# A decoder block on eight cores: one exponential for the decayed queries, states scaled on GpSimd, two steps moved to VectorE, a new phase order, and fewer waits ahead of the down projection

## The chip, the cores and the metric

The kernel runs on all 8 cores of one Trainium2 chip. Each core takes half of one of four sequences (four segments of 512 rows with two rows of halo) and runs the same program on its own data. The metric is the device time of the slowest core, in microseconds, from the start of the execution to its end. The cores exchange nothing.

## The reference

One decoder block. Heads of forgetting attention and heads of HGRN2 (a recurrence with a decay per channel, in chunks of 64 tokens) mix the tokens in parallel; then come a cross attention to a memory and a gated feed-forward with a convolution over three tokens, each with a residual and a layer norm:

```
mix = concat(forgetting_attention(q, k, v, log_f), silu(g) * rms_norm(hgrn2(q, k, v, log_f))) @ w_out
x   = layer_norm(ALPHA * x + mix)
x   = layer_norm(ALPHA * x + cross_attention(x, mem))
u   = conv3(x @ w_up) + b;  a, g = split(u)
x   = layer_norm(ALPHA * x + (silu(g) * a) @ w_down)
```

For one chunk of HGRN2, with `cum` the sum of the log decays within the chunk:

```
o_intra   = (qc, kc with exp(cum_t - cum_s), causal) @ vc
o_inter   = (qc * exp(cum)) @ state
k_dec     = kc * exp(last - cum)
new_state = exp(last) * state + k_dec^T @ vc
```

## The kernel before

The program has two parts. `mix` computes both mixers of a core; `post` all that follows: the out projection with layer norm 1, the memory attention with layer norm 2, the up projection with the convolution, and the down projection with layer norm 3.

**The mixers.** There are 16 query blocks n, four passes (p = n // 4, two attention heads and one HGRN2 head each) of four blocks (j = n % 4) of 512 query tokens, each with its 1024 tokens of keys and values. Attention goes in steps: block n has 8 j + 8 steps of 128 keys, 320 in all. A step is three phases: S (scores on TensorE into banks 0 to 3), E (two exponentials on ScalarE, `act_exps`) and V (values on TensorE into banks 4 and 5). Everything else is spread between the steps: the projections (k, vi, q, f, qr, g), and the HGRN2 chain of block n. That chain is: log decays by four passes of ScalarE over 1024 columns (s1 to s4); their sums `sum` on VectorE (R3); differences to the end of a chunk (tails, R2) and to its middle, token 31 (mids, R4); exponentials of these on ScalarE (tail_e; e_neg into En; e_pos into Ea, and Ec of R3 itself; ends into el, the decay of a whole chunk); decayed keys on GpSimd (kd), turned by TensorE (T) and copied to SBUF (T_d); keys and queries relative to the middle (ktl, qt) and queries relative to the chunk's start (qe); scores within chunks (sc, sc_d); state sums (st, st_o) and the ten states Sal one after another on VectorE (st_d); their bf16 copies Sbf on GpSimd (sb, three pieces); the output o, from the scores and from Sbf with qe; then o_d (copy to osb), square (osq), ss (sum of squares on TensorE), ss_d, comb, eu, gain, and the product with the gate on GpSimd (mixed).

**What sets the order.** Each engine runs its instructions in the order of the program, and that order is a table: `TABLE` gives each phase of a block a time in steps, `timetable()` sorts all phases by it, and each engine's function goes through the sorted plan and issues those phases that it owns. The same table sets which of the two banks 6 and 7 each result of TensorE uses; `take` makes TensorE wait there until the result before it in that bank has been read. Before the change `TABLE` has 12 entries, and passes 1 and 2 share four of them.

**The down projection.** The up projection runs over 22 feature tiles i and five column blocks j of 411 columns. For each, ScalarE and VectorE do the convolution in three buffers TA and TG, ScalarE the silu, and GpSimd writes the product into H and signals `gated`. The down projection goes over 16 row tiles of 128 rows, two halves each, with 22 matmuls over H and WD per half. GpSimd's queue issues the loads of WD too, one per feature tile at j = 2, and SP's queue the loads of the residual and the stores of the result.

## Time and profile before

| | us |
|---|---|
| median of three runs | 1413.1 (1412.65 to 1414.61) |
| the profiled execution's own time | 1415.7 |
| its span, first to last instruction, on the slowest core (core 2) | 1414.2 |
| spans of the eight cores | 1397.4 to 1414.2 |
| mixers end, first matmul of the out projection (core 2) | 685.73 |
| first down matmul (core 2) | 1251.42 |

A span is what the profile's rows lie in; the execution's own time has 1.5 us around it. Busy time of an engine is the time in which it ran an instruction; a row's idle time is that just before the instructions of its group, with the instruction that ended it. The granted clock is 1.00 at TensorE's upper level of 2.4 GHz and 0.5 at its lower of 1.2 GHz; a window shows the mean. A window's row has its start and end, its length, then for each engine the busy us and in brackets the number of instructions, in the order TensorE matmuls (PE), TensorE weight loads (PEld), VectorE (DVE), ScalarE (ACT), GpSimd (POOL) where the row doesn't name them, then the mean granted clock, the busy share of the DMA engines and their GB/s.

### The profile page before, as it was taken

The numbers are of one execution on the slowest core, as the hardware profiler recorded it, in microseconds if no ns is written. First come the engines' busy times: TensorE is split into PE (matmuls) and PEld (weight loads), VectorE is DVE, ScalarE is ACT, GpSimd is POOL, SyncE is SP. The second block draws the span as 40 slices with busy tenths as digits, with TensorE's granted clock in tenths as the row PEclk, the third lists the DMA queues.
The fourth block names the chain that finished last, engine by engine and source line by source line (L and its number), as shares of the span: only waits on it lengthen the run. The fifth ranks groups of instructions, "written<-read, shape, count | busy, mean of one in ns | idle before, by whom it ended". The sixth has DMA issues, their size and how long they took to land.

```text
span 1414.2 us, 33832 instructions; the slowest of 8 cores (1397.4 to 1414.2 us)
## 1 busy us (share of the span) xinstructions
PE 1324.0 (94%) x10709; PEld 758.9 (54%) x10709; DVE 893.0 (63%) x1743; ACT 928.5 (66%) x1601; POOL 325.7 (23%) x372
## 2 busy tenths in 40 slices
PE   2899999999999999999699998999999999989997
PEld 1566656656655666555355553445555555534443
DVE  1666664676557746753387546988888888834434
ACT  0278886998989997999376554886666666621111
POOL 1212141223211411211111000015444545410000
PEclk9899999999999999996699999999999999999999
DMA  9481312622351515120576331333333333313232
GB/s 144 69 149 32 62 32 50 128 45 44 65 109 33 91 32 89 34 53 10 129 163 150 70 58 33 132 127 61 53 61 53 60 53 61 53 53 119 95 114 105
DMA packets 30825, 108.73 MB, mean 77 GB/s; under 512 B 3672, under 2 KB 4056, under 8 KB 25536
## 3 DMA queue, kind: packets, MB, share of 16 engines
q0 software_dynamic: 20704, 69.61, 28.7%
q1 hardware_dynamic: 9952, 36.95, 7.3%
...
## 4 chain that ended last, share of the span: by engine, by line
PE 46%; ACT 1%; issue 1%; DVE 1%; DMA 1%; POOLq 0%; ACTq 0%; POOL 0%; DVEq 0%
PE ps L1600 21%; PE ps L1550 18%; PE ps L1574 4%; PE ps L1502 1%; DMA at_WU<-wslab 1%; PE ps L1560 1%; ACT at_junk L1660 1%; PE ps L1517 1%; ACT at_xb L1672 0%; DVE at_y L1790 0%; PE ps L1585 0%; PE ps L1533 0%; DVE at_VW L1841 0%; DVE at_st L1794 0%; DVE at_xo L1814 0%
## 5 line engine op out<-in xcount | busy, mean ns | idle before, releaser
L905 ACT ACTIVATE sb_PT<-ps,sb_Bk 128x512 bf16<-128x512 f32 (+3 forms) x640 | 371.7, 661 | 57.2 <-PE ps L622 41.0
L1600 PE MATMUL ps<-at_XT,at_WU 128*128 128x413 bf16 (+1 forms) x1760 | 309.1, 338 | 0.9 <-DVE at_TA L1866 0.9
L1600 PEld LDWEIGHTS ps<-at_XT,at_WU 128*128 128x128 bf16 x1760 | 171.5, 98 | 137.4 <-issue 1.3
L1866 DVE SCALAR_TENSOR_TENSOR at_TG<-ps,sb_pp,at_TG 128x411 f32<-128x411 f32 (+1 forms) x220 | 140.9, 640 | 50.7 <-ACT at_TG L1739 50.7
L1491 POOL TENSOR_TENSOR at_H<-at_TG,at_TA 128x411 bf16<-128x411 f32 (+1 forms) x110 | 116.5, 1059 | 241.0 <-ACT at_TG L1747 238.9
L1550 PE MATMUL ps<-at_WD,at_H 128*128 128x512 bf16 x704 | 154.8, 384 | 4.7 <-POOL at_H L1491 4.7
L1866 DVE SCALAR_TENSOR_TENSOR at_TA<-ps,sb_pp,at_TA 128x411 f32<-128x411 f32 (+1 forms) x220 | 139.9, 636 | 5.4 <-ACT at_TA L1739 5.4
L649 PE MATMUL ps<-sb_V,sb_PT 128*128 128x65 bf16 x2368 | 127.7, 197 | 4.8 <-ACT sb_PT L905 2.6
L649 PEld LDWEIGHTS ps<-sb_V,sb_PT 128*128 128x128 bf16 x2368 | 104.3, 100 | 48.6 <-issue 26.4
L708 PE MATMUL ps<-sb_WA,at_xb 128*128 128x256 bf16 x1024 | 127.0, 279 | 1.6 <-DVE sb_oh L1221 0.5
L1739 ACT ACTIVATE at_TG<-ps,sb_pp 128x411 f32<-128x411 f32 (+1 forms) x110 | 76.3, 694 | 71.7 <-PE ps L1600 71.7
L1550 PEld LDWEIGHTS ps<-at_WD,at_H 128*128 128x128 bf16 x704 | 69.4, 99 | 90.0 <-issue 8.7
L708 PEld LDWEIGHTS ps<-sb_WA,at_xb 128*128 128x128 bf16 x1024 | 98.8, 100 | 22.9 <-issue 6.9
L622 PE MATMUL ps<-sb_QT,sb_KT 64*128 64x512 bf16 (+3 forms) x640 | 106.6, 381 | 4.5 <-ACT sb_PT L905 3.5
L1660 ACT ACTIVATE at_junk<-at_yo,at_st 128x1024 bf16<-128x1024 f32 x16 | 18.4, 1149 | 128.5 <-DVE at_st L1794 128.5
L1739 ACT ACTIVATE at_TA<-ps,sb_pp 128x411 f32<-128x411 f32 (+1 forms) x110 | 76.3, 693 | 29.9 <-PE ps L1600 29.9
L1790 DVE SCALAR_TENSOR_TENSOR at_yo<-at_xo_in,ps 128x512 f32<-128x512 f32 x32 | 22.0, 687 | 94.9 <-PE ps L1550 94.9
...
L573 POOL CAST sb_Sbf<-sb_Sal 128x512 bf16<-128x512 f32 (+1 forms) x48 | 27.8, 592 | 189.2 <-DVE sb_Sal L1210 189.1
L1660 ACT ACTIVATE at_junk<-at_y,at_st 128x1024 bf16<-128x1024 f32 (+1 forms) x34 | 39.1, 1149 | 42.6 <-DVE at_st L1794 42.5
L718 PE MATMUL ps<-at_xb,sb_WB 128*128 128x512 bf16 x256 | 63.9, 395 | 2.1 <-DMA sb_WB<-winB 1.6
L697 PE MATMUL ps<-at_xb,sb_WA 128*128 128x512 bf16 x256 | 61.7, 387 | 1.8 <-DVE sb_KT L1076 1.0
...
## 6 DMA issues: line engine op xcount, KB each, us to landing
...
at_xin<-xn SPq DMA_DIRECT2D x16, 512.0 KB, 3.9
x2s<-at_X SPq DMA_DIRECT2D x16, 512.0 KB, 2.7
at_xo_in<-x2s SPq DMA_DIRECT2D x16, 512.0 KB, 3.8
out<-at_xo SPq DMA_DIRECT2D x16, 512.0 KB, 2.8
...
```

The lines of the kernel that those rows point to most:

```text
L622: mm = e.matmul(ps[i[x]][:, 0:512 - off], KT[p % 2][r, 128 * kt:128 * kt + 128], QT[n % 2][r, off:512], start=True, stop=not diag)
L649: mm = e.matmul(ps[4 + x][:, 65 * q:65 * q + 65], PT[(2 * t + x) % NPT][:, 128 * q - off:128 * q - off + 128], V1[p % 2][:, kt, x, :], sta ...
L697: mm = e.matmul(pt[:, :], WA[p % 2][:, c, 0:128], x_of(n, k)[:, c, :], start=(c == 0), stop=(c == NCH - 1))
L708: mm = e.matmul(pt[:, 256 * t:256 * t + 256], x_of(n, k)[:, c, 256 * half + 128 * t:256 * half + 128 * t + 128], WA[p % 2][:, c, 128:384], ...
L718: mm = e.matmul(pt[:, :], WB[p % 2][:, c, 0:128], x_of(n, k)[:, c, :], start=(c == 0), stop=(c == NCH - 1))
L905: e.activation(out=PT[no % NPT][:, 0:512 - off], in_=ps[sring.of.get((t, x), 0)][:, 0:512 - off], func=AF.Exp, scale=0.125, bias=Bk[j][:, ...
L1491: e.tensor_tensor(out=H[:, i, 411 * j:411 * j + m], in0=TG[k][:, 0:m], in1=TA[k][:, 0:m], op=ALU.mult).then_inc(*gated(i, j))
L1550: mm = e.matmul(ps[i][0:n, :], lhsT, wgt[:, c, half * 512:(half + 1) * 512], start=(c == 0), stop=(c == nk - 1))
L1600: mm = e.matmul(ps[k][:, 0:w], WU[n % 4][:, c, :], XT[:, c, 411 * j:411 * j + w], start=(c == 0), stop=(c == NCH - 1))
L1660: e.activation(out=junk[0:n, :], in_=yb[0:n, :], func=AF.Square, bias=s[0:n, 2:3], accum_out=s[0:n, 3:4]).then_inc(*stat("sq", ln, t))
L1739: e.activation(out=(TG if br else TA)[k][:, 0:m], in_=ps[ring.of.get(("u", i, j, br), 0)][:, 2:m + 2], func=AF.Identity, bias=pp[:, PP_CB ...
L1866: e.scalar_tensor_tensor(out=buf[:, 0:m], in0=ps[ring.of.get(("u", i, j, br), 0)][:, c0:c0 + m], scalar=pp[:, cw:cw + 1], in1=buf[:, 0:m], ...
```

## The change

1. One exponential for the decayed queries. `act_pos` no longer makes Ec, `dve_qe` is gone, and the output matmuls use qt (queries relative to the chunk's middle) for the states too. What is missing, the decay from the chunk's start to its middle, is a factor per key channel: `act_ends` now makes two numbers per chunk (el gets columns 31 and 63 of a chunk), and `pool_states` multiplies the state by the first instead of copying it.
2. The copy of the turned keys (T_d) goes from ScalarE to VectorE (`dve_keys_turned`). The square of the output goes from ScalarE to VectorE and is part of o_d: the copy to osb, then the product of the bank with osb.
3. `TABLE` has 16 entries, one per block, with new times.
4. Down projection: instead of waiting for all five blocks of `gated` ahead of row tile 0, TensorE waits ahead of each row tile for the last column block that it reads. The loads of WD are issued two per feature tile in the first 11.
5. The last row tile: the shift of tile 14 comes ahead of the residual of tile 15, and the last shift and its store go in two halves.

```diff
-    {("f", 0): -67.33, ("gate",): -156.68, ("f_d", 0): -62.34, ("gz",): -86.51, ("ge",): -220.95, ("gs",): -70.27,
+    {("ge",): -225.799, ("gate",): -152.065, ("s1",): -140.674, ("s2",): -112.94, ("gz",): -108.497, ("s3",): -95.624,
...
-        for key, t in TABLE[(0, 4, 4, 8)[p] + j].items():
+        for key, t in TABLE[n].items():
...
-                el = [M("el%d" % i, [128, 10], F32) for i in range(2)]
+                el = [M("el%d" % i, [128, 10, 2], F32) for i in range(2)]
...
-                    e.tensor_copy(out=Sbf[:, a:b, :], in_=Sal[:, a:b, :]).then_inc(*state_b(n, k))
+                    e.tensor_tensor(out=Sbf[:, a:b, :], in0=Sal[:, a:b, :], in1=el[n % 2][:, a:b, 0:1].broadcast_to([128, b - a, 128]),
+                                    op=ALU.mult).then_inc(*state_b(n, k))
...
-                        mm = e.matmul(pt[:, 64 * m:64 * m + 64], Sbf[:, 2 + m, :], qe[:, 2 + 64 * m:66 + 64 * m], start=False,
+                        mm = e.matmul(pt[:, 64 * m:64 * m + 64], Sbf[:, 2 + m, :], qt[:, 2 + 64 * m:66 + 64 * m], start=False,
...
-                    e.wait_ge(*o_sq.past(n))
+                    e.wait_ge(*o_sb.past(n))
                     e.matmul(pt[:, :], ones_v[:], osq[:]).then_inc(*ss_ps(n))
...
-                    e.activation(out=el[n % 2][:], in_=chunks(R3[:])[:, 6:16, 63], func=AF.Exp).then_inc(*ends(n))
+                        for k in range(3):
+                            e.wait_ge(*state_b.past(n - 2, k))
+                    e.activation(out=el[n % 2][:], in_=chunks(R3[:])[:, 6:16, 31:64:32], func=AF.Exp).then_inc(*ends(n))
...
                     e.activation(out=Ea[:], in_=R4[:, 62:576], func=AF.Exp).then_inc(*e_mid(n))
-                    e.activation(out=Ec[:], in_=R3[:, 510:1024], func=AF.Exp).then_inc(*e_cum(n))
...
-                def act_keys_turned(e, n):
-                    e.wait_ge(*kt_ps.past(n))
-                    if n:
-                        e.wait_ge(*st_ps.past(n - 1, 2))
-                    e.activation(out=kdT[:].rearrange("p t n -> p (t n)"), in_=pb[bank_of["T", n]][:, :], func=AF.Copy).then_inc(*kdT_sb(n))
-
-                def act_square(e, n):
-                    e.wait_ge(*o_sb.past(n))
-                    if n:
-                        e.wait_ge(*ss_ps.past(n - 1))
-                    e.activation(out=osq[:], in_=osb[:], func=AF.Square).then_inc(*o_sq(n))
...
+                def dve_keys_turned(e, n):
+                    e.wait_ge(*kt_ps.past(n))
+                    if n:
+                        for m in range(3):
+                            once(e, st_ps, "e", n - 1, m)
+                            once(e, st_ps, n - 1, m)
+                    e.tensor_copy(out=kdT[:].rearrange("p t n -> p (t n)"), in_=pb[bank_of["T", n]][:, :]).then_inc(*kdT_sb(n))
...
+                        e.wait_ge(*ss_ps.past(n - 1))
+                    e.tensor_copy(out=osb[:], in_=bank("o", n)[:, :]).then_inc(*o_sb("c", n))
+                    e.wait_ge(*o_sb.past("c", n))
+                    e.tensor_tensor(out=osq[:], in0=bank("o", n)[:, :], in1=osb[:], op=ALU.mult).then_inc(*o_sb(n))
...
-                        if j == 2:
-
-                            e.wait_ge(*y_ps.past(1, NT - 1, 1))
-                            e.dma_start(out=WD[:, i, :], in_=w_down[128 * i:128 * (i + 1), :]).then_inc(*wd_in(i))
+                        if i < NFT // 2 and j in (2, 3):
+
+                            if (i, j) == (0, 2):
+                                e.wait_ge(*y_ps.past(1, NT - 1, 1))
+                            f = 2 * i + j - 2
+                            e.dma_start(out=WD[:, f, :], in_=w_down[128 * f:128 * (f + 1), :]).then_inc(*wd_in(f))
...
+                ready = -1
                 for t in range(16):
-                    for j in range(5):
-                        if t == 0:
-                            e.wait_ge(*gated.past(NFT - 1, j))
+                    last = (SEG * (t // 4) + 128 * (t % 4) + 127) // 411
+                    if last > ready:
+                        e.wait_ge(*gated.past(NFT - 1, last))
+                        ready = last
                     pe_rows(e, 2, t, NFT, H, WD)
...
+                parts = (slice(0, 512), slice(512, 1024)) if (ln, t) == (2, 15) else (slice(0, 1024),)
+                for k, cs in enumerate(parts):
+                    e.scalar_tensor_tensor(out=dst[0:n, cs], in0=dst[0:n, cs], scalar=st[t % 2][0:n, 5:6], in1=gb[0:n, 1, cs], op0=ALU.mult,
+                                           op1=ALU.add).then_inc(*xn(ln, t, k))
```

The order of the instructions follows from the table. On ScalarE, around the last steps of block 14 and the first of block 15 (L905 and L949 are the exponentials of the scores), before:

```order
L946 ACTIVATE sb_R<-sb_R 128x1024
L905 ACTIVATE sb_PT<-ps,sb_Bk 128x512 x2
L905 ACTIVATE sb_PT<-ps,sb_Bk 128x384 x2
L979 ACTIVATE sb_osq<-sb_osb 128x512
L905 ACTIVATE sb_PT<-ps,sb_Bk 128x256 x2
L905 ACTIVATE sb_PT<-ps,sb_Bk 128x128 x2
L973 ACTIVATE sb_kdT<-ps 128x1024
L905 ACTIVATE sb_PT<-ps,sb_Bk 128x512 x2
L985 ACTIVATE sb_lm<-ps 128x512
L905 ACTIVATE sb_PT<-ps,sb_Bk 128x512 x2
L952 ACTIVATE sb_En<-sb_R 128x576
L905 ACTIVATE sb_PT<-ps,sb_Bk 128x512 x32
```

and of the change at the same place:

```order
L992 ACTIVATE sb_R<-sb_R 128x1024
L949 ACTIVATE sb_PT<-ps,sb_Bk 128x512 x2
L988 ACTIVATE sb_el<-sb_R 128x20
L949 ACTIVATE sb_PT<-ps,sb_Bk 128x384 x2
L949 ACTIVATE sb_PT<-ps,sb_Bk 128x256 x2
L949 ACTIVATE sb_PT<-ps,sb_Bk 128x128 x2
L998 ACTIVATE sb_En<-sb_R 128x576
L949 ACTIVATE sb_PT<-ps,sb_Bk 128x512 x2
L1018 ACTIVATE sb_lm<-ps 128x512
L949 ACTIVATE sb_PT<-ps,sb_Bk 128x512 x42
```

The square (osq) and the key copy (kdT) are gone from between the exponentials, and the run of exponentials of 512 columns behind it has 42 in place of 32.

On VectorE, at the same place (the scaling of block 14's attention output, `ps<-ps,sb_wq`, its norm, sb_rc and sb_On, and the copy of the HGRN2 output of block 14, sb_osb), before:

```order
L1251 TENSOR_TENSOR ps<-ps,sb_wq 128x260 x2
L1227 COPY sb_osb<-ps 128x512
L1221 COPY sb_oh<-ps 128x2
L1260 TENSOR_SCALAR sb_rc<-ps 128x4
L1262 RECIPROCAL sb_rc<-sb_rc 128x4
L1266 TENSOR_TENSOR sb_On<-ps,sb_rc 128x4x64
```

and of the change:

```order
L1285 TENSOR_TENSOR ps<-ps,sb_wq 128x260 x2
L1259 COPY sb_osb<-ps 128x512
L1261 TENSOR_TENSOR sb_osq<-ps,sb_osb 128x512
L1201 COPY sb_kdT<-ps 128x1024
L1252 COPY sb_oh<-ps 128x2
L1294 TENSOR_SCALAR sb_rc<-ps 128x4
L1296 RECIPROCAL sb_rc<-sb_rc 128x4
L1300 TENSOR_TENSOR sb_On<-ps,sb_rc 128x4x64
```

The square follows the copy, and the key copy of block 15 stands right behind it, ahead of block 14's norm.

On VectorE, from the residual of the last row tile (or the shift of tile 14, if that comes first) to the end (`at_yo,at_st<-at_xo_in,ps` is the residual, `at_xo<-at_yo` the gain, `at_xo<-at_xo` the shift), before:

```order
L1790 SCALAR_TENSOR_TENSOR at_yo_14565,at_st_14593<-at_xo_in_14561,ps 128x512 x2
L1794 TENSOR_SCALAR at_st_14593<-at_st_14593 128x1
L1814 SCALAR_TENSOR_TENSOR at_xo_14566<-at_xo_14566,at_st_14592,at_gb 128x1024
L1806 SCALAR_TENSOR_TENSOR at_xo_14567<-at_yo_14565,at_st_14593,at_gb 128x1024
L1814 SCALAR_TENSOR_TENSOR at_xo_14567<-at_xo_14567,at_st_14593,at_gb 128x1024
```

and of the change:

```order
L1856 SCALAR_TENSOR_TENSOR at_xo_14588<-at_xo_14588,at_st_14614,at_gb 128x1024
L1830 SCALAR_TENSOR_TENSOR at_yo_14587,at_st_14615<-at_xo_in_14583,ps 128x512 x2
L1834 TENSOR_SCALAR at_st_14615<-at_st_14615 128x1
L1846 SCALAR_TENSOR_TENSOR at_xo_14589<-at_yo_14587,at_st_14615,at_gb 128x1024
L1856 SCALAR_TENSOR_TENSOR at_xo_14589<-at_xo_14589,at_st_14615,at_gb 128x512 x2
```

The shift of tile 14 has gone ahead of the residual, and the last shift is two instructions of 512 columns.

## Rows read from the trace of the kernel before

**Rows 1.** The page: busy us, share of the span and instructions of each engine.
```profile
PE 1324.0 (94%) x10709; PEld 758.9 (54%) x10709; DVE 893.0 (63%) x1743; ACT 928.5 (66%) x1601; POOL 325.7 (23%) x372
```

**Rows 2.** The chain of waits from 686 us on, share of the span by engine.
```profile
PE 46%; ACT 1%; issue 1%; DVE 1%; DMA 1%; POOLq 0%; ACTq 0%; POOL 0%; DVEq 0%
```

**Rows 3.** Core 2's windows in the mixers; sum over 130:180, 280:330, 430:480.
```profile
80.00:580.00 500.00, 485.27 (x5449) 307.90 (x5447) 315.82 (x697) 430.47 (x724) 118.30 (x114) 0.99 0.36 65
580.00:630.00 50.00, 48.04 (x479) 28.69 (x478) 34.84 (x69) 48.07 (x81) 13.99 (x14) 1.00 0.18 33
630.00:680.00 50.00, 42.59 (x502) 25.58 (x500) 16.14 (x43) 43.09 (x78) 6.76 (x8) 0.66 0.16 34
...
sum 150.00, PE 143.76 PEld 90.64 DVE 106.75 ACT 141.08 POOL 50.48; mean PE 47.92 PEld 30.21 DVE 35.58 ACT 47.03 POOL 16.83
```

**Rows 4.** Timeline (start, length) and two windows where the down matmuls begin.
```profile
1251.42 10.87 PE L1550 MATMUL ps<-at_WD,at_H 128*128 128x512 bf16 x37 [4.72 <-POOL at_H L1491]
...
1395.73 10.52 PE L1550 MATMUL ps<-at_WD,at_H 128*128 128x512 bf16 x48
...
1240.00:1246.00 6.00, 6.00 (x36) 3.31 (x34) 4.98 (x10) 4.03 (x7) 3.02 (x4) 1.00 0.23 35
1250.00:1257.00 7.00, 5.58 (x14) 1.98 (x15) 0.00 (x0) 0.00 (x0) 1.05 (x1) 0.51 0.29 105
```

**Rows 5.** Groups of GpSimd: product into H, issues of down weights.
```profile
L1491 POOL TENSOR_TENSOR at_H<-at_TG,at_TA 128x411 bf16<-128x411 f32 (+1 forms) x110 | 116.5, 1059 | 241.0 <-ACT at_TG L1747 238.9
...
L1476 POOL DMA_DIRECT2D at_WD<-w_down x22 | 13.0, 592 | 0.0
```

**Rows 6.** Timeline of the end, and the page's row of the stores.
```profile
1407.35 1.28 DVE L1814 SCALAR_TENSOR_TENSOR at_xo<-at_xo,at_st,at_gb 128x1024 f32<-128x1024 f32 x1
1409.16 0.20 ACT L1665 ACTIVATE at_st<-at_st 128x1 f32<-128x1 f32 x1
1409.94 1.28 DVE L1814 SCALAR_TENSOR_TENSOR at_xo<-at_xo,at_st,at_gb 128x1024 f32<-128x1024 f32 x1
...
out<-at_xo SPq DMA_DIRECT2D x16, 512.0 KB, 2.8
```

**Rows 7.** Groups in the mixers, by form: ScalarE, VectorE, GpSimd.
```profile
L973 ACT ACTIVATE sb_kdT<-ps 128x1024 bf16<-128x1024 bf16 x16 | 16.6, 1037 | 2.0 <-PE ps L805 1.7
L959 ACT ACTIVATE sb_Ec<-sb_R 128x514 f32<-128x514 f32 x16 | 10.4, 647 | 0.0
L979 ACT ACTIVATE sb_osq<-sb_osb 128x512 bf16<-128x512 f32 x16 | 10.2, 638 | 2.5 <-DVE sb_osb L1227 2.5
...
L1152 DVE TENSOR_TENSOR sb_R<-sb_R 128x576 f32<-128x576 f32 x16 | 14.7, 919 | 0.2 <-DVE sb_R L1136 0.2
L1189 DVE TENSOR_TENSOR sb_stb<-ps,sb_cst 128x512 bf16<-128x512 f32 x16 | 11.0, 686 | 6.7 <-PE ps L813 6.7
L1183 DVE TENSOR_TENSOR sb_qe<-sb_qr,sb_Ec 128x512 bf16<-128x512 f32 x16 | 10.9, 683 | 0.0
L1272 DVE COPY sb_A<-ps 128x512 bf16<-128x512 bf16 x16 | 6.7, 418 | 1.9 <-PE ps L763 1.7
...
L573 POOL CAST sb_Sbf<-sb_Sal 128x512 bf16<-128x512 f32 x32 | 23.3, 742 | 112.1 <-DVE sb_Sal L1210 112.1
L578 POOL TENSOR_TENSOR sb_A<-sb_osb,sb_gf 128x512 bf16<-128x512 f32 x16 | 21.0, 1315 | 139.5 <-DVE sb_osb L1240 139.5
L573 POOL CAST sb_Sbf<-sb_Sal 128x128 bf16<-128x128 f32 x16 | 4.7, 292 | 77.1 <-DVE sb_Sal L1210 77.1
```

**Rows 8.** Groups of ScalarE from 580 to 680 us, by form.
```profile
L905 ACT ACTIVATE sb_PT<-ps,sb_Bk 128x512 bf16<-128x512 f32 x101 | 61.8, 696 | 3.2 <-PE ps L622 2.9 <-PE ps L630 0.2
L973 ACT ACTIVATE sb_kdT<-ps 128x1024 bf16<-128x1024 bf16 x2 | 2.1, 1056 | 0.0
L979 ACT ACTIVATE sb_osq<-sb_osb 128x512 bf16<-128x512 f32 x3 | 1.9, 636 | 0.2 <-DVE sb_osb L1227 0.2
L959 ACT ACTIVATE sb_Ec<-sb_R 128x514 f32<-128x514 f32 x2 | 1.2, 616 | 0.0
```

More of the change, by code:

```diff
@@ L810, in pe_chunk_scores @@
                     e.wait_ge(*ktld.past(n))
[L811 removed]
+                    e.wait_ge(*qtd.past(n))
                     for t in range(4):
@@ L1819, in dve_norm @@
                 for t in range(nt):
+                    last = (ln, t) == (2, 15)
+                    if last:
+                        dve_shift(e, ln, t - 1)
                     dve_res(e, ln, t)
-                    if t >= 1:
+                    if t >= 1 and not last:
                         dve_shift(e, ln, t - 1)
```

288 lines of the change are left out of this document (151 added, 137 removed), and 116 rows, old and new, of the table TABLE.

## The prediction

> **What bounds the kernel now.** I read the page's busy shares first: TensorE 94%, ScalarE 66%, VectorE 63%, GpSimd 23% [rows 1]. The chain of waits says the same in another way: from 686 us on, 46% of the span is TensorE and no other engine has more than 1% [rows 2]. So only what shortens or unblocks TensorE counts; the question for each edit is where TensorE stands still. That is read from the windows [rows 3]. In the mixers from 80 to 580 us TensorE is busy 485.27 of 500 us, so 14.7 us at most could be won there by better feeding. From 580 to 630 ScalarE is busy 48.07 and TensorE 48.04 of 50 us: both are full. From 630 to 680 ScalarE has 43.09, TensorE only 42.59 us, at a mean granted clock of 0.66: the last query block has no projections left to fill TensorE, and the exponentials of the scores set the pace. The stages behind the mixers are left as they are but for two places. At 1246.7 us the last up matmul ends and the first down matmul starts at 1251.42, 4.72 us later, released by GpSimd's last product into H [rows 4].
>
> **Down waits.** The change lets the first row tile wait only for column block 0 of the last feature tile (0 at t = 0, 1 from t = 3), which GpSimd finished four blocks before the one that now releases TensorE. The bank that the first down tile takes was last used by up block 2, the downs' weights are loaded in the first half of the stage, and TensorE's next wait for `gated` comes three row tiles later. Nothing I find is late next, so the whole 4.72 us goes. The clock goes with it. In 1250 to 1257 us the granted clock averages 0.51, that is the lower level of 1.2 GHz, behind the standstill; in 1240 to 1246 us, with TensorE busy throughout, it was 1.00 [rows 4]. The first 37 down matmuls took 10.87 us; 48 near the end took 10.52, or 0.219 each, at which 37 take 8.1. So 2.8 us more come back. **Term 1: 7.5 us.** Bounds: 4.7 (the clock falls all the same) to 7.5.
> What pays: two weight loads instead of one are issued per feature tile in the first eleven, at j = 2 and 3. An issue takes GpSimd 592 ns, and it stands idle 241.0 us over the 110 products, over 2 us ahead of each [rows 5]; what is queued behind is one product into H, and ScalarE waits for that three blocks later. I cost it at nothing; without that cover it would be 11 x 0.6 = 6.6 us.
>
> **The end.** The shift of row 14 took 1.28 us from 1407.35 on, ahead of the gain of row 15; ScalarE had its factor ready at 1409.36, but the last shift began at 1409.94 and took 1.28 more [rows 6]. With row 14 moved ahead, the last shift can start at about 1409.45, in halves of 0.64 to 0.69 (half of that row; the 128x512 VectorE multiply of rows 7), and ends at about 1410.8 instead of 1411.2. The last store is half as large: 512 KB take 2.8 us [rows 6], so it gains 0 to 1.4; the trace has no store of half the size, and I take 0.2, near the end at which only the part per byte shrinks. **Term 2: 0.6 us** (0.4 to 1.8).
>
> **Mixers, off ScalarE.** Per query block it loses the second query exponential (647 ns), the copy of the turned keys (1037) and the square (638): 2.32 us, 37 over 16 blocks [rows 7]. `ends` grows by ten columns, which I cost at nothing: at the 1037 ns per 1024 columns of the key copy they are 0.01 us. In 580 to 680 us seven of them stand, 2.1 + 1.9 + 1.2 = 5.2 us [rows 8]. There ScalarE sets the pace, and TensorE has 9.4 us of standstill to give back. The 101 exponentials there have a mean of 696 ns but together only 61.8 us of busy time, so neighbours overlap by 0.08 each; seven such overlaps off 5.2 leave 4.6, and I take 4.5. **Term 3: 4.5 us** (0 to 9.4).
> In the three stretches where a pass ends, 130 to 180, 280 to 330, 430 to 480, ScalarE is busy 141.08 of 150 us and TensorE stands 6.2 [rows 3]. ScalarE loses about 3 x 2 x 2.3 = 14 us there, but TensorE can't give back more than it stands. I take two thirds. **Term 4: 4 us** (0 to 14.7, all that TensorE stands from 80 to 580).
>
> **Mixers, onto VectorE and GpSimd.** VectorE loses the multiply of qe (683 ns, and a 2-column one) and gains the square, which reads PSUM and SBUF like the 128x512 mask multiply of 686 ns, and the key copy of 1024 bf16 from PSUM. The nearest row is the 128x512 bf16 copy of 418 ns [rows 7]: the key copy costs between that and twice it, 0.84; I take 0.7, nearer to twice. Net 0.5 us a block, 8 us in all, against 184 us in which VectorE is idle from 80 to 580 [rows 3]. Cost: nothing, unless it stands in VectorE's queue (below).
> GpSimd's cast of the states becomes a multiply. The cast takes 742 ns (292 for one state), the nearest two-input row is 1315 ns at the same size: +0.57, twice a block, and less for the single state. About 20 us more on GpSimd, which waits 112 us for VectorE's states already [rows 7]. Ahead of the output matmuls it makes the last states up to 0.6 us later; TensorE runs scores and values in between. Zero to 16 x 0.6 = 9.6, I take zero.
> Banks 6 and 7 carry all TensorE results but scores and attention output. The o bank is held 0.69 us longer (two VectorE instructions read it), the T bank 1.04 - 0.7 = 0.3 shorter. Net 0.4 a block, 6 us if every later user waited; from 80 to 580 all reasons together cost 14.7, so I take it inside the third that term 4 leaves out.
> The new order swaps neighbours nearly everywhere and changes no count. TensorE's list of projections is the same; I give the table by itself no sign.
>
> **A rule against the change.** VectorE's 128x576 subtraction of two SBUF inputs takes 919 ns, while the 128x512 multiply scales to 768 [rows 7]; something delays it by 0.15. The Trainium skill, SBUF — State Buffer, section "Who interferes with whom", says that a VectorE instruction with two SBUF inputs and a GpSimd instruction that reads SBUF exclude each other for the whole instruction. By that rule the longer state multiplies block more.
> Worked out from rows alone: 0.15 us of delay is hidden in VectorE's idle time; if each of the 48 multiplies held VectorE up by its added 0.57, it would be 27 us, and with a quarter of it at a moment when TensorE waits, +7 us. That is rival E; the sum goes by the 0.15.
>
> **Sum.** 7.5 + 0.6 + 4.5 + 4 = 16.6 us. The profiled execution took 1415.7 us (span 1414.2, 1.5 around it), so 1399.1 in its own terms; the median of the runs is 2.6 lower, 1413.1, so I predict **1396.5 us**.
>
> **Rivals.**
> A. The mixers give nothing: TensorE is at 97% from 80 to 580, the short standstills have other reasons (drains of banks 6 and 7), and a longer time at the lower clock in the tail absorbs the rest. Only terms 1 and 2: 1413.1 - 8.1 = 1405.0. For it: TensorE is as full as ScalarE in 580 to 630. Chance 0.20.
> B. The order works as well: half of 14.7 and all 9.4 of the tail, 16.7 + 8.1 = 24.8: 1388.3. For it: the slack is there. Against: nothing shows that order is what costs. Chance 0.15.
> C. The down wait only moves: the first down tile meets a weight load or a bank instead. Without term 1, 1413.1 - 9.1 = 1404.0. Against: the loads now end some 150 us earlier. Chance 0.05.
> D. The other side: the key copy now stands in VectorE's queue and waits there for TensorE's transposes, with every drain of banks 6 and 7 queued behind it, and TensorE waits for those. ScalarE lost 2.0 us over its 16 copies this way [rows 7], 0.13 each. The point from which it decides is 16.6 / 16 = 1.04 us a block; at 1.3 us it gives 1413.1 + 4.2 = 1417.3. Chance 0.07.
> E. VectorE held up by the longer state multiplies on GpSimd: 1396.5 + 7 = 1403.5. For it: the 0.15. Against: VectorE's 184 us of idle time. Chance 0.05.
> The forecast has 0.48.
>
> **How the numbers follow.** The range goes from just under B to just over A, 1386 to 1407; it holds the forecast, A, B, C and E, and leaves out D and the outer ends, less than 2 in 10. A change of 0.2% (2.8 us) is about what a measurement of this kernel can tell. All cases but D are faster by more: 0.93, less 0.03 for the part of A where new costs eat the 8.1. D is split 0.05 slower, 0.02 same. Faster 0.90, same 0.05, slower 0.05.
>
> **What the changed profile would show.** Term 1: no idle time ahead of the first down matmul, granted clock 1.00 through it, and the span from the last up matmul to the last down residual shorter by 7.5. Term 2: last shift in two halves, row 14's ahead of the last residual. Term 3: the mixers' end earlier by 8 or more on every core, ScalarE in the last 100 us with no copies or squares. Term 4: TensorE's busy share from 80 to 580 above 97%. GpSimd: state multiplies near 1.3 us. VectorE: key copy near 0.7, square 0.69. Wrong it would be if VectorE's key copy shows waits of near 1 us for the transposes, if output matmuls wait for GpSimd's states, or if the clock in the mixers' tail falls longer than before.

## The result and the profile after

| | before | after |
|---|---|---|
| median of five runs, us | 1412.65 (1410.24 to 1414.61) | 1420.78 (1418.23 to 1422.46) |
| ratio | | 1.0055, interval 1.004 to 1.007 |
| profiled execution, spans of the eight cores | 1397.4 to 1414.2 | 1404.1 to 1416.7 |
| mixers end, first matmul of the out projection, core 2 | 685.7 | 694.1 |
| first down matmul, core 2 | 1251.4 | 1256.4 |

The change is 0.55% slower, and 1396.5 us with 0.90 on faster had been forecast. The profiled execution after took 1418.2 us; its slowest core is core 5, before it was core 2. The page's row of engines after (core 5), to [rows 1]:

```profile
PE 1312.4 (93%) x10709; PEld 755.6 (53%) x10709; DVE 895.2 (63%) x1744; ACT 899.6 (64%) x1553; POOL 338.2 (24%) x372
```

ScalarE has 29 us less to do (928.5 to 899.6) and GpSimd 12.5 more. TensorE's row is lower only because it is another core's: core 5 had 1311.7 us busy before. Windows of core 2 after, to [rows 3] (columns as there):

```profile
80.00:580.00 500.00, 475.31 (x5297) 300.88 (x5295) 309.82 (x677) 395.02 (x668) 129.12 (x114) 0.99 0.35 60
580.00:630.00 50.00, 47.64 (x467) 27.80 (x465) 34.41 (x68) 44.00 (x72) 14.03 (x11) 1.00 0.22 44
630.00:680.00 50.00, 45.00 (x540) 28.79 (x537) 19.97 (x48) 43.14 (x76) 10.77 (x12) 0.69 0.24 44
```

From 80 to 580 us ScalarE went from 430 to 395 us, and TensorE, which was to gain, from 485.27 to 475.31: ten microseconds more of standstill where the forecast had four fewer. At 630 to 680 the granted clock is 0.69 (0.66 before).

Behind the mixers the profile is the one forecast. TensorE's timeline of core 2 after (start, length), and two windows, to [rows 4]:

```profile
1245.68 10.86 PE L1638 MATMUL ps<-at_XT,at_WU 128*128 128x413 bf16 x61
1256.38 6.85 PE L1588 MATMUL ps<-at_WD,at_H 128*128 128x512 bf16 x31
```

```profile
1246.00:1254.00 8.00, 8.00 (x48) 4.44 (x46) 6.77 (x12) 5.02 (x10) 3.18 (x3) 1.00 0.01 3
1256.00:1263.00 7.00, 7.00 (x35) 3.23 (x33) 3.40 (x7) 1.67 (x3) 2.30 (x3) 1.00 0.63 226
```

No idle time stands ahead of the first down matmul, and the clock is 1.00 on both sides of it. The end on core 5, to [rows 6]:

```profile
1409.70 0.69 DVE L1830 SCALAR_TENSOR_TENSOR at_yo<-at_xo_in,ps 128x512 f32<-128x512 f32 x1 [4.03 <-PE ps L1588]
1410.83 1.28 DVE L1846 SCALAR_TENSOR_TENSOR at_xo<-at_yo,at_st,at_gb 128x1024 f32<-128x1024 f32 x1
1412.88 1.41 DVE L1856 SCALAR_TENSOR_TENSOR at_xo<-at_xo,at_st,at_gb 128x512 f32<-128x512 f32 x2 [0.76 <-ACT at_st L1705]
```

From the start of the last residual to the end of the span it takes 6.98 us (1409.70 to 1416.68) in place of 7.79 on core 2 before (1406.37 to 1414.16). The groups of core 2 after that answer to [rows 7], VectorE and then GpSimd:

```profile
L1201 DVE COPY sb_kdT<-ps 128x1024 bf16<-128x1024 bf16 x16 | 11.0, 690 | 13.5 <-PE ps L850 12.4 <-issue 0.9
L1261 DVE TENSOR_TENSOR sb_osq<-ps,sb_osb 128x512 bf16<-128x512 f32 x16 | 11.1, 692 | 1.7
L1184 DVE TENSOR_TENSOR sb_R<-sb_R 128x576 f32<-128x576 f32 x16 | 11.9, 747 | 0.2 <-DVE sb_R L1168 0.2
```

```profile
L617 POOL TENSOR_TENSOR sb_Sbf<-sb_Sal,sb_el 128x512 bf16<-128x512 f32 x32 | 34.8, 1091 | 128.5 <-DVE sb_Sal L1241 128.4
L617 POOL TENSOR_TENSOR sb_Sbf<-sb_Sal,sb_el 128x128 bf16<-128x128 f32 x16 | 6.7, 421 | 61.7 <-DVE sb_Sal L1241 61.6
```

The key copy takes 690 ns, the square 692; a multiply of four states takes 1091, not 1315. The sizes were well guessed. What TensorE waits for on core 5 from 80 to 580 us (line, what it waited for, us in total, times, longest):

```profile
PE ps L912 <- DVE sb_kdT L1201: 2.8, 2, 1.6
PE ps L870 <- DVE sb_R L1136: 1.6, 2, 0.8
PE ps L753 <- DVE sb_Sal L1241: 1.3, 2, 0.7
```

Before, no wait of TensorE there for one line of another engine summed to more than 1.1 us. Now the list is led by VectorE's results, the key copy (L1201) first; it has another 1.0 us further down (L733).

**A ruler.** The scores' exponentials are the same 640 in every version, so the time from the first of block n to the first of block n + 1 is the length of block n (of block 15, to its last). In the table, e1 to e18 are the experiments of the next section. Means over cores 0 to 3 of the profiled executions, in us, worked out from the traces; the last column is the sum of all 16 blocks, the next to last the ratio to the runs of before on the same chip:

| version | 2 | 3 | 5 | 6 | 7 | 10 | 14 | 15 | ratio | sum |
|---|---|---|---|---|---|---|---|---|---|---|
| before | 42.0 | 68.3 | 29.3 | 44.7 | 60.3 | 44.6 | 45.0 | 43.4 | 1 | 591.4 |
| changed | 40.5 | 70.0 | 31.7 | 47.9 | 63.7 | 46.8 | 45.9 | 42.6 | 1.0055 | 604.2 |
| e1 parts 4, 5 | 42.0 | 68.3 | 29.2 | 44.7 | 60.3 | 44.6 | 45.0 | 43.0 | 0.9950 | 591.1 |
| e2 all operations, old order | 45.8 | 69.4 | 29.4 | 49.6 | 60.4 | 49.1 | 45.8 | 42.6 | 1.0070 | 607.7 |
| e4 one exponential | 43.2 | 69.0 | 29.1 | 46.2 | 60.4 | 46.1 | 45.3 | 42.6 | 0.9972 | 595.8 |
| e5 key copy | 44.7 | 68.2 | 29.3 | 47.2 | 60.4 | 47.2 | 44.6 | 43.2 | 1.0029 | 599.4 |
| e6 square | 42.5 | 68.0 | 28.9 | 45.1 | 60.6 | 45.1 | 45.8 | 43.4 | 0.9965 | 595.3 |
| e9 wait only | 41.9 | 68.1 | 29.1 | 44.7 | 60.8 | 44.6 | 45.0 | 43.3 | 0.9953 | 591.2 |
| e10 idle multiply | 41.9 | 67.7 | 29.2 | 45.3 | 60.3 | 45.2 | 45.0 | 42.3 | 0.9960 | 590.7 |
| e11 key copy early | 42.0 | 70.4 | 29.2 | 46.0 | 60.3 | 46.0 | 44.6 | 43.5 | 1.0003 | 596.3 |
| e14 e11 refined | 42.3 | 68.6 | 29.4 | 45.9 | 60.2 | 45.5 | 44.5 | 42.8 | 0.9975 | 593.5 |
| e18 e2 with e14's edits | 43.1 | 69.0 | 29.2 | 46.8 | 60.3 | 47.1 | 45.8 | 42.9 | 1.0020 | 600.0 |
| e13 changed, waits turned | 40.5 | 69.5 | 31.6 | 46.6 | 62.8 | 47.8 | 45.9 | 44.4 | 1.0026 | 603.5 |

Of the changed kernel's 12.8 us, blocks 5, 6, 7 and 10 have 11.2. e5 to e8 ran on a chip on which one die was disturbed in the kernel before as well; their ratio is that of the other die's slowest core (median over the runs in which that die was undisturbed; 1411.4 us before), without an interval.

The granted clock goes with the table. Between 240 and 600 us it falls to its lower level on no core before, nor in e1, e4, e6, e9, e10 and e15. In e5 it does so 15 times over the eight cores, for 3.4 us each; in e11 6 times, in e14 once; in e2 16 times, in the changed kernel 5 and in e13 6 times, for 3.4 or 6.8 us each.

### The profile page after: what moved, and what is told of

Read it like the earlier page. It is cut to its first block, busy times and chain, and to the rows that moved or that the text cites. A ratio compares the mean times of both kernels' runs of the same rounds, so it can differ in the third digit from the quotient of the medians.

```text
span 1416.7 us, 33836 instructions; the slowest of 8 cores (1404.1 to 1416.7 us)
## 1 busy us (share of the span) xinstructions
PE 1312.4 (93%) x10709; PEld 755.6 (53%) x10709; DVE 895.2 (63%) x1744; ACT 899.6 (64%) x1553; POOL 338.2 (24%) x372
## 3 DMA queue, kind: packets, MB, share of 16 engines
q0 software_dynamic: 20704, 69.61, 28.9%
q8 instruction: 95, 1.56, 0.4%
## 4 chain that ended last, share of the span: by engine, by line
PE 45%; issue 2%; ACT 2%; DMA 1%; DVE 1%; DVEq 0%; ACTq 0%; POOL 0%; POOLq 0%
PE ps L1638 21%; PE ps L1588 17%; PE ps L1612 4%; DMA at_WU<-wslab 1%; PE ps L1540 1%; PE ps L1598 1%; DVE at_y L1830 1%; ACT at_junk L1700 1%; ACT at_xb L1712 1%; PE ps L1555 1%; PE ps L1623 0%; PE ps L1571 0%; DVE at_st L1834 0%; ACT at_st L1703 0%; DVE at_VW L1886 0%
## 5 line engine op out<-in xcount | busy, mean ns | idle before, releaser
L949 ACT ACTIVATE sb_PT<-ps,sb_Bk 128x512 bf16<-128x512 f32 (+3 forms) x640 | 370.4, 658 | 94.9 <-PE ps L667 73.9
L753 PE MATMUL ps<-sb_WA,at_xb 128*128 128x256 bf16 x1024 | 123.5, 275 | 4.1 <-DVE sb_Sal L1241 1.3
L617 POOL TENSOR_TENSOR sb_Sbf<-sb_Sal,sb_el 128x512 bf16<-128x512 f32 (+1 forms) x48 | 41.3, 868 | 187.3 <-DVE sb_Sal L1241 187.1
```

The source lines that it names most:

```text
L753: mm = e.matmul(pt[:, 256 * t:256 * t + 256], x_of(n, k)[:, c, 256 * half + 128 * t:256 * half + 128 * t + 128], WA[p % 2][:, c, 128:384], ...
L949: e.activation(out=PT[no % NPT][:, 0:512 - off], in_=ps[sring.of.get((t, x), 0)][:, 0:512 - off], func=AF.Exp, scale=0.125, bias=Bk[j][:, ...
```

## The experiments

**Which part costs: e1 to e6 and e17.** e17 is before with part 4, e1 with parts 4 and 5; e2 is the changed kernel with the table of before, e3 the operations of before in the new table; e4, e5 and e6 are e1 with one of the mixers' edits, in the old order.

```diff
 e4
-    e.tensor_copy(out=Sbf[:, a:b, :], in_=Sal[:, a:b, :])
+    e.tensor_tensor(out=Sbf[:, a:b, :], in0=Sal[:, a:b, :], in1=el[n % 2][:, a:b, 0:1].broadcast_to(...), op=ALU.mult)
-    e.activation(out=Ec[:], in_=R3[:, 510:1024], func=AF.Exp)
 e5
-    ScalarE: e.activation(out=kdT, in_=bank T, func=AF.Copy)
+    VectorE: e.tensor_copy(out=kdT, in_=bank T)
 e6
-    ScalarE: e.activation(out=osq[:], in_=osb[:], func=AF.Square)
+    VectorE: e.tensor_tensor(out=osq[:], in0=bank("o", n)[:, :], in1=osb[:], op=ALU.mult)
```

> The kernel before with parts 4 and 5 of the change alone (waits of the down projection per row tile with the loads of WD two per tile, and the last row tile in halves); the mixers are untouched. In the profile of the changed kernel the time from the first down matmul to the end was 3.3 to 3.7 us shorter than before and the first down matmul came 3 to 6 us sooner after the mixers' end, while the mixers ended 8 to 16 us later. All theories of the mixers' loss say the same here: about 8 us faster than before, 1404 to 1406. If it is within 2 us of before, the two terms of the prediction that were put behind the mixers are wrong too.

> The kernel before with part 4 alone (waits of the down projection per row tile, loads of WD two per feature tile in the first eleven); the last row tile and the mixers as before. By the prediction's term 1 it gives 7.5 us (4.72 of standstill and 2.8 of the lower clock), bounds 4.7 to 7.5: 0.9946 to 0.9967. Parts 4 and 5 together measured 0.9950, 7.0 us; with term 2 at 0.6 us this run is at 0.9950 to 0.9960. If the down waits gave only the standstill and the last row tile the rest: 0.9965 to 0.9975.

e1: 0.9950 (0.9936 to 0.9963), median 1408.6. e17: 0.9951 (0.9936 to 0.9966), 1409.4. Term 1 is right: 6.9 us by the times against 7.5. Part 5 gives 0.81 us in the traces, less than these intervals can show. TensorE on core 2 of e17:

```profile
1239.83 8.05 PE L1602 MATMUL ps<-at_XT,at_WU 128*128 128x413 bf16 x45
1247.92 14.41 PE L1552 MATMUL ps<-at_WD,at_H 128*128 128x512 bf16 x65
```

> The changed kernel with the 12-entry table of before (without its entries for qe and the square; the key copy of block 0 moved from -22.74 to -22.2, behind its transposes). Theory O, the operations cost: VectorE has the key copy and the square, its drains of banks 6 and 7 come later, and TensorE waits for them in any order: 1416 to 1422. Theory T, the new order costs and the operations are harmless or a gain: 1392 to 1404.

e2: 1.0070 (1.0058 to 1.0082), 1424.4. The operations cost, and theory T has fallen. The new order takes 0.15% off, less than the two intervals can tell apart. It moves the loss, though: against e2 blocks 2, 6 and 10 are 5.3, 1.7 and 2.3 us shorter, blocks 5 and 7 2.3 and 3.3 longer. What costs in blocks 5 and 7, which lose next to nothing in the old order, no run takes apart.

> The operations of before in the order of the new table, with parts 4 and 5. The new table has no entries for qe and the square; they are put right behind qt and 0.3 steps behind o and o_d, and the key copy, on ScalarE again, at most 0.8 steps behind its transposes. Theory T (the order costs): 1415 to 1423. Theory O (the operations on VectorE cost): 1400 to 1408, near the run with parts 4 and 5 alone.

e3: 1.0447 (1.0430 to 1.0464), 1477.5, outside both. It tells nothing of the order by itself: that table has no places for the key copy and the square on ScalarE, and mine were bad ones.

> The kernel before with parts 4 and 5 and of the mixers only the single exponential (qe and its exponential gone, states scaled on GpSimd), in the old order; key copy and square stay on ScalarE. If the moves to VectorE are what costs, this is at or below the run with parts 4 and 5 alone, 1398 to 1405. If the scaled states are what costs (1092 ns in place of 742 for four states, and the next block's decayed queries wait for this block's output matmuls since both use one tile), 1410 to 1420. If the new table costs, 1398 to 1405 as well.

e4: 0.9972 (0.9961 to 0.9984), 1410.6: the single exponential costs 0.22%, 3.1 us, where ScalarE lost 10.4 us.

> The run with parts 4 and 5 alone (0.9950 of before), and of the mixers only the key copy on VectorE, in the old order. The two steps moved to VectorE together cost 0.98% in the old order (1.0070 with all operations, 0.9972 with the single exponential alone), 13.9 us. Theory K: the copy is the cause, since it waits in VectorE's queue for the transposes and the drains of banks 6 and 7 stand behind it: 1.002 to 1.005. Theory S: the square is the cause: 0.995 to 0.997 here.

> The run with parts 4 and 5 alone (0.9950 of before), and of the mixers only the square on VectorE as part of o_d, in the old order. Theory S: the bank of the output is read by two instructions, so it comes free 0.69 us later, and the other drains stand behind: 1.001 to 1.005. Theory K: 0.995 to 0.997. If both this and the run with the key copy lie near 1.000, the cost is VectorE time as such, wherever it stands.

e5: 1.0029, e6: 0.9965. The key copy costs 0.79%, 11 us, the square 0.15%, 2.1 us. The sum with e4, 1.0066, is e2's 1.0070: the three costs add up. By the ruler's sums they do as well, 17.2 against 16.6 us, but in other shares: 8.3 for the key copy, 4.2 for the square, 4.7 for the single exponential. So the key copy is the largest either way, and a share is known to 2 or 3 us. Why the square costs was not tried.

**The two moves taken back in the new order: e7 and e8.**

> The changed kernel (1.0055 of before) with the key copy back on ScalarE, at most 0.8 steps behind its transposes. Theory K: 0.994 to 1.000. Theory S: 1.003 to 1.007. A third outcome, slower than the changed kernel: the new order was laid out for a key copy on VectorE, and on ScalarE it stands among exponentials at the wrong places, as with all operations of before in that order (1.0447).

> The changed kernel (1.0055 of before) with the square back on ScalarE, 0.3 steps behind o and o_d. Theory S: 0.994 to 1.000. Theory K: 1.003 to 1.007. Slower than the changed kernel: the square stands at wrong places among the exponentials.

e7: 1.0194, e8: 1.0234, the third outcome of each. The new order fits its operations alone, and neither run says which of them costs.

**Why the key copy costs: e9 to e11, e14.** Compare one place of e1 and e5, the end of block 10 on core 3. Timelines (start, length), e1 first:

```profile
470.76 0.61 PE L805 MATMUL ps<-sb_cst,sb_kd 128*128 128x128 bf16 x8
471.52 1.02 ACT L973 ACTIVATE sb_kdT<-ps 128x1024 bf16<-128x1024 bf16 x1
471.88 0.77 DVE L1251 TENSOR_TENSOR ps<-ps,sb_wq 128x260 f32<-128x260 f32 x2
472.56 0.42 DVE L1171 TENSOR_TENSOR sb_qt<-sb_qh,sb_Ea 128x2 bf16<-128x2 f32 x1
472.91 0.68 DVE L1172 TENSOR_TENSOR sb_qt<-sb_qr,sb_Ea 128x512 bf16<-128x512 f32 x1
473.23 0.49 PE L825 MATMUL ps<-sb_vt,sb_kdT 128*128 128x128 bf16 x4 [0.18 <-issue]
```

```profile
477.60 0.61 PE L805 MATMUL ps<-sb_cst,sb_kd 128*128 128x128 bf16 x8
478.72 0.77 DVE L1253 TENSOR_TENSOR ps<-ps,sb_wq 128x260 f32<-128x260 f32 x2
479.40 0.42 DVE L1173 TENSOR_TENSOR sb_qt<-sb_qh,sb_Ea 128x2 bf16<-128x2 f32 x1
479.74 0.68 DVE L1174 TENSOR_TENSOR sb_qt<-sb_qr,sb_Ea 128x512 bf16<-128x512 f32 x1
480.34 0.68 DVE L1163 COPY sb_kdT<-ps 128x1024 bf16<-128x1024 bf16 x1
481.70 0.49 PE L825 MATMUL ps<-sb_vt,sb_kdT 128*128 128x128 bf16 x4 [1.82 <-DVE sb_kdT L1163]
```

In e1 ScalarE takes the copy 0.15 us behind the transposes (470.76 + 0.61), while VectorE does the scaling of the attention output (L1251) and qt beside it; the state sums (L825) start 1.86 us behind the transposes. In e5 the copy stands third in VectorE's queue behind the same work, starts 2.13 us behind the transposes, and the state sums come 3.49 us behind them, after 1.82 of standstill. Every core of e5 has this standstill of 1.82 us at the ends of blocks 6 and 10, 16 in all, and behind 15 of them the clock falls; in e1, without it, never. Windows of e5, core 3 (the lower level lasts from 482.9 to 486.3):

```profile
470.00:481.50 11.50, 9.31 (x109) 6.08 (x109) 8.34 (x17) 9.49 (x17) 8.32 (x11) 1.00 0.58 108
481.70:486.50 4.80, 4.80 (x45) 2.72 (x46) 2.11 (x5) 3.00 (x7) 0.00 (x0) 0.64 1.06 188
```

```diff
 e9: VectorE, at the key copy's place; ScalarE keeps the copy
+    e.wait_ge(*kt_ps.past(n))
 e10: VectorE, at the same place
+    e.tensor_tensor(out=jout, in0=jin, in1=jin[:, 0:1] spread, op=ALU.mult)
 e11: e5, the entry of T_d in four rows of the table
-    35.41    53.72    44.74    47.89
+    33.99    52.25    43.84    46.12
 e14: e11 with T_d of block 3 at 53.72 again, and
-    e.wait_ge(*kt_ps.past(n)); six waits for state sums of block n - 1
+    six waits for state sums of block n - 1; e.wait_ge(*kt_ps.past(n))
```

> Parts 4 and 5 with the mixers of before, and one wait more: VectorE waits for the transposes of the keys at the place of the key copy, but the copy itself stays on ScalarE (block 0's wait at -22.2). Theory W (the prediction's rival D): the waiting in VectorE's queue delays the drains behind it, and this run alone costs most of what the key copy on VectorE costs (its undisturbed die ended 11 to 12 us later than that of the run with parts 4 and 5 alone): 1.001 to 1.004 of before. Theory L: the copy comes late because it stands behind other work in VectorE's queue (the scaling of the attention output and qt, 1.9 us, ahead of it in blocks 6 and 10), while ScalarE took it 0.15 us after the transposes; then the wait alone costs next to nothing: 0.994 to 0.997.

> Parts 4 and 5 with the mixers of before, and at the place of the key copy VectorE has a multiply of 512 columns into an unused tile, near 0.69 us, that waits for nothing and that nothing waits for; the key copy stays on ScalarE. Theory V (VectorE time as such is what costs, wherever it stands): 0.999 to 1.003. Theory L (what costs is that TensorE's state sums wait for a copy that comes late): 0.994 to 0.998, since VectorE is idle 37% of the mixers.

> The run with only the key copy on VectorE, with the copy moved up in VectorE's order in blocks 2, 3, 7, 11 and 15 (four table entries), to 0.35 steps behind its transposes: in blocks 7 and 11 it now stands ahead of the scaling of the attention output and qt, not behind them. Theory L: blocks 6 and 10, which took 47.2 us each from their first exponential to the next block's with the key copy on VectorE and 44.6 to 44.7 without, take 45 to 46, block 2 (44.7 against 42.0) comes down as well, and the whole is 4 to 8 us faster than with the key copy at its old place. Theory W or V: no change, as the wait and the work stay.

> The run with only the key copy on VectorE, moved up behind its transposes in blocks 2, 7, 11 and 15 (not in block 3, where moving it up cost block 3 2.2 us), and with the six old waits ahead of that for the transposes. If lateness is all that the key copy on VectorE costs, this comes near parts 4 and 5 alone: 0.995 to 0.998. With its VectorE time as a cost of its own (the idle multiply at its place cost 0.6 us in each of blocks 6 and 10): 0.998 to 1.000.

e9: 0.9953 (0.9939 to 0.9967). Waiting in VectorE's queue costs nothing here. e10: 0.9960 (0.9927 to 0.9993), with 0.6 us in each of blocks 6 and 10 and nothing elsewhere, for 16 multiplies of 751 ns on VectorE.

e11: 1.0003 (0.9993 to 1.0012). Block 2 is back at 42.0, blocks 6 and 10 at 46.0, but block 3 took 2.2 us more; whether from the copy's place or from banks 6 and 7, which the same entry deals out, wasn't tried. e14: 0.9975 (0.9964 to 0.9986). Two edits to order alone took the move's cost from 0.79% to 0.25%, and of the 15 falls of the clock one is left. (The earlier entry in block 2 also changes what two results of TensorE find ahead of them in their bank; at blocks 6 and 10 nothing of the kind changes.) Theory L holds and W has fallen; V is left with 0.6 of the 2.5 us in each of blocks 6 and 10.

**The same in the changed kernel: e13.** The end of block 6 on core 5 of the changed kernel:

```profile
326.75 0.61 PE L850 MATMUL ps<-sb_cst,sb_kd 128*128 128x128 bf16 x8
328.23 0.69 DVE L1201 COPY sb_kdT<-ps 128x1024 bf16<-128x1024 bf16 x1 [1.71 <-PE ps L850]
328.84 0.76 DVE L1285 TENSOR_TENSOR ps<-ps,sb_wq 128x260 f32<-128x260 f32 x2
329.38 0.22 PE L912 MATMUL ps<-sb_stb,sb_vt 128*128 128x128 bf16 x1 [1.56 <-DVE sb_kdT L1201]
```

VectorE did nothing from the transposes' end at 327.36 to 328.23. The trace's records of its waits there (start us, length, kind, line, semaphore):

```
327.400 0.021 EVENT_SEMAPHORE L1196 S[151]   transposes
327.469 0.021 EVENT_SEMAPHORE L538  S[155]   state sums, five more like it, 0.069 apart
327.813 0.021 EVENT_SEMAPHORE L538  S[155]   the last of them
328.229 0.691 COPY L1201
```

Six waits that had been met long ago are worked off one by one after the transposes' signal. The output matmul (L912) waits for this copy because it takes the bank the transposes lay in.

> The changed kernel (1.0055 of before) with one thing else: ahead of the key copy VectorE has seven waits, first that for the transposes and then six for state sums of the block before, met long ago; here the six stand first. In the changed kernel's trace the seven follow each other by 69 ns, and the copy starts 0.83 us after the transposes' signal (block 7 on core 5), while ScalarE, with one wait behind it, started the same copy within 0.15 us of them before. Theory Q (the copy is late for TensorE, whatever makes it late): 0.41 us sooner at each of the 16 copies; where TensorE waits for it (blocks 6 and 10, 1.2 to 1.6 us each, and the clock behind) all of it comes back: 1.001 to 1.0045. If TensorE's waits for the copy do not matter to the time: 1.005 to 1.006.

e13: 1.0026 (1.0013 to 1.0038). The same place there:

```profile
320.39 0.61 PE L850 MATMUL ps<-sb_cst,sb_kd 128*128 128x128 bf16 x8
321.45 0.69 DVE L1201 COPY sb_kdT<-ps 128x1024 bf16<-128x1024 bf16 x1 [1.19 <-PE ps L850]
322.61 0.22 PE L912 MATMUL ps<-sb_stb,sb_vt 128*128 128x128 bf16 x1 [1.15 <-DVE sb_kdT L1201]
```

The copy starts 1.06 us behind the first transpose, not 1.48, and TensorE's wait is shorter by the same 0.41. The times say 0.29%, 4 us, for the order of seven waits. In the profiled executions blocks 6 and 7 are 2.2 us shorter; the sum is only 0.7 lower, since block 10 is 1.0 longer and block 15, with more of the lower clock, 1.8. Most of block 10's excess is a load's: TensorE waits there for the input rows (L781, at_xb) for 2.4 us on core 0 and 1.9 on core 3, in the changed kernel's profile 1.4 on core 2; on the cores without such a wait and without a fall of the clock the block takes 46.0 to 46.1 us in place of 46.5.

**What the single exponential costs: e12, e15.**

```diff
 e12: e4 with
-    qt = M("qt", [128, 514], BF16)
+    qts = [M("qt%d" % i, [128, 514], BF16) for i in range(2)]
 e15: e1 with
-    e.tensor_copy(out=Sbf[:, a:b, :], in_=Sal[:, a:b, :])
+    e.tensor_tensor(out=Sbf[:, a:b, :], in0=Sal[:, a:b, :], in1=el[n % 2][:, a:b] spread, op=ALU.mult)
```

> The run with the single exponential in the old order (0.9972 of before, 3 us slower than parts 4 and 5 alone), with two tiles for the decayed queries in turn, so that those of block n no longer wait for the output matmuls of block n - 1. If the shared tile is what the single exponential costs: 0.994 to 0.996. If it is the longer state multiply on GpSimd (1092 ns for four states in place of 742), or the order: 0.997 to 0.998.

> Parts 4 and 5 with the mixers of before, and on GpSimd the cast of the states turned into a multiply with the chunk's decay, of the same form as in the change (qe, its exponential, the key copy and the square stay as before). The states are then scaled by one factor too many: the output isn't the reference's. If the longer GpSimd instruction is what the single exponential costs (blocks 6 and 10 took 46.1 to 46.2 us in place of 44.6 to 44.7 with it, and two tiles for the decayed queries did not change that): 0.9965 to 0.998, with blocks 6 and 10 at 45.5 or more. If it is where the decayed queries stand and what they wait for: 0.9945 to 0.996, blocks 6 and 10 at 44.7 to 45.0.

e15 scales the states by one factor too many, so its output is not the reference's. e12: 0.9976 (0.9966 to 0.9986), as e4: the shared tile isn't it. e15: 0.9963 (0.9950 to 0.9975). Its 0.13% is less than e1 and e15 can be told apart by, but blocks 6 and 10 take 45.5 and 45.4 us, 0.8 of the 1.5 that e4 has there. The traces show what happens in these blocks. VectorE's subtractions at the end of block 6, core 3, e1 and then e15 (start, length):

```profile
314.24 1.17 DVE L1143 TENSOR_TENSOR sb_R<-sb_R 128x576 f32<-128x576 f32 x1
315.97 0.75 DVE L1152 TENSOR_TENSOR sb_R<-sb_R 128x576 f32<-128x576 f32 x1
```

```profile
315.86 1.60 DVE L1144 TENSOR_TENSOR sb_R<-sb_R 128x576 f32<-128x576 f32 x1
317.98 0.99 DVE L1153 TENSOR_TENSOR sb_R<-sb_R 128x576 f32<-128x576 f32 x1
```

Such a subtraction takes 0.74 to 0.76 us with no long GpSimd instruction beside it; the three longer ones overlap GpSimd's instructions on the states (the last also the decayed keys). With the 2-column multiply for qt, which goes from 0.42 to 0.84, VectorE is held up 1.1 us longer in e15 than in e1 on core 3, in block 6 and again in block 10. That fits the 0.8 us in place and size; no run tests it by itself, and the rest of e4's cost stays open.

**The tail: e16, and all together: e18.**

```diff
 e16: e1 with, on VectorE in place of ScalarE
+    the key copy for n >= 14, the square for n >= 13 (T_d of block 15 at 46.12)
```

> Parts 4 and 5, and the moves to VectorE only at the end of the mixers: the key copy of blocks 14 and 15 and the square of blocks 13 to 15, which takes two copies and three squares, 4.0 us, off ScalarE between 580 us and the mixers' end; all else as before. By the prediction's term 3 ScalarE sets the pace there and nearly all of that comes back: 0.9920 to 0.9930. By what the blocks took in the changed kernel (block 15 42.6 to 43.2 us whatever ScalarE had lost, block 14 45.0 to 45.9) at most 1 us comes back: 0.9943 to 0.996. If it is at or below parts 4 and 5 alone it is the fastest version.

e16: 0.9946 (0.9933 to 0.9959), 1407.0, not to be told from e1. The windows of blocks 14 and 15, core 3, e1 and then e16:

```profile
582.00:627.00 45.00, 43.26 (x445) 26.46 (x445) 30.02 (x58) 43.17 (x74) 10.39 (x9) 1.00 0.16 31
627.00:669.40 42.40, 36.31 (x470) 22.65 (x469) 14.18 (x35) 39.78 (x71) 6.77 (x8) 0.76 0.17 32
```

```profile
584.50:629.80 45.30, 43.31 (x443) 26.45 (x443) 32.61 (x62) 40.57 (x70) 10.40 (x9) 1.00 0.17 29
629.80:672.90 43.10, 37.45 (x471) 22.90 (x469) 14.85 (x36) 39.29 (x69) 6.77 (x8) 0.72 0.22 39
```

ScalarE's wait for scores (L622) in block 15, e1 and then e16:

```profile
ACT sb_PT L905 <- PE ps L622: 1.7, 3, 0.6
```

```profile
ACT sb_PT L905 <- PE ps L622: 3.7, 6, 0.8
```

ScalarE has 3.1 us less to do (82.95 to 79.86), and it waits for TensorE 2.0 us more instead. In block 14 TensorE is busy 43.3 of 45 us, and in block 15 its mean clock is 0.72 to 0.76: ScalarE was one of two full engines. TensorE's waits in block 15 of e16, core 3:

```profile
PE ps L622 <- ACT sb_PT L905: 2.0, 6, 0.5
PE ps L649 <- ACT sb_PT L905: 1.2, 5, 0.3
PE ps L649 <- DVE sb_On L1281: 1.1, 1, 1.1
```

In e1 the first two were 2.3 and 2.5, and the third was not there. So the relief gave back 1.6 us of waits for ScalarE's exponentials, and a new wait for VectorE, which now has the square and the key copy, took 1.1 of it. e16 moves work and doesn't remove it; what a pure removal would give was not tried.

> All operations of the change in the old order (1.0070 of before), with the key copy moved up behind its transposes in blocks 2, 7, 11 and 15 and the six old waits ahead of that for the transposes, the two edits that took the move of the key copy alone from about 1.003 to 0.9975. If the parts add up: 1.0000 to 1.0025, at or below the changed kernel with its new order (1.0055) and near the changed kernel with the waits turned round (1.0026); the new order is then no better than four entries of the old table. If the square and the scaled states make VectorE so full that the early copy gives nothing: 1.005 to 1.007.

e18: 1.0020 (1.0010 to 1.0031), 1419.3 on a chip with 1416.7 before. The parts add up to 1.0012. With three entries and one order of waits changed in the old table, the change's operations are faster than in its own.

No version with an edit inside the mixers beat parts 4 and 5 alone by more than its interval; e1, e16 and e17 are the fastest, 0.5% under before and 1% under the changed kernel.

## Why the prediction was wrong

**Down waits (term 1, 7.5 us).** Right in place, reason and size: 6.9 measured, standstill and half clock gone. **The end (term 2, 0.6).** 0.81 in the traces, inside its bounds of 0.4 to 1.8; e1 and e17 can't show it in the times.

**Off ScalarE (terms 3 and 4, 8.5 us).** This failed in both. Term 4 took two thirds of TensorE's standstill at the pass ends as ScalarE's doing, from ScalarE's 94% of busy time there. A busy share is no wait. TensorE's waits in the trace of before, core 2, were there to be read (280 to 330 us, then 130 to 180 us; columns as above):

```profile
PE ps L868 <- DVE sb_oh L1221: 0.6, 1, 0.6
PE ps L868 <- DVE sb_gf L1118: 0.5, 1, 0.5
```

```profile
PE ps L697 <- DVE sb_KT L1076: 1.0, 1, 1.0
PE ps L877 <- ACT sb_osq L979: 0.6, 1, 0.6
```

In the three stretches they name ScalarE once, for 0.6 us, and VectorE for 3.9 in all: most of the standstill was VectorE's before the change gave VectorE more. Term 3 took ScalarE's busy 43 of 50 us for the pace and all of TensorE's 9.4 us of standstill for ScalarE's to give back; e16 takes 4.0 us of instructions off it there and gets 0.6 back, inside its interval: most of ScalarE's freed time became waits for TensorE, and TensorE had a new wait for VectorE.

**Onto VectorE (costed at nothing).** The step that failed most. The prediction set 0.5 us a block against 184 us in which VectorE is idle. That is an average; the key copy comes where VectorE is busy (the attention output's scaling, qt) and TensorE needs it within 2 us. It costs 11 us by the times in the old order (8.3 by the ruler), with the clock behind each stand: from the trace of e5, 1.8 us of standstill make 2.5 us of block. The prediction's own sign for this ("key copy shows waits of near 1 us for the transposes") looked at the wrong side: VectorE's wait for TensorE is harmless (e9), TensorE's wait for VectorE is not.

**The square and the o bank.** Put inside the slack of term 4, it costs 0.15% by the times and 4.2 us by the ruler. **State multiply.** 1091 ns rather than the 1315 assumed. It was costed at nothing, and the single exponential that needs it costs 0.22%; the multiply alone has 0.8 us in each of blocks 6 and 10. So the lower end of nothing for these edits was the wrong end to take.

**The table.** "No sign" is what was measured: 0.15% of gain against the old order for the same operations, inside the intervals.

**The rivals.** D gave 1417.3 and lies nearest to the time. It had the key copy in VectorE's queue right and the reason wrong: it wanted the drains behind the waiting copy late, and e9, in the old order, shows that waiting free; what is late is the copy itself. E, VectorE held up by GpSimd, is seen in small: VectorE's 128x576 subtraction took 919 ns before and 937 in e15, with the longer multiplies, and 747 in the changed kernel, where on core 2 none of the sixteen runs beside a GpSimd instruction for more than 0.04 us. The Trainium skill, SBUF — State Buffer, section "Who interferes with whom", has a VectorE instruction with two SBUF inputs and a GpSimd instruction that reads SBUF contend; the trace agrees, with the 0.75 us subtraction of block 6 stretched to 1.17 in e1 and 1.60 in e15. The means over sixteen hide it: only a few of these instructions meet GpSimd's, some of them in blocks 6 and 10, where e15 loses. A was the right base: parts 4 and 5 alone, which it gave as 1405.0, measured 0.9950 x 1413.1 = 1406.
